# A mixture-of-experts decoder layer on one core: the last chunk's route rewritten, its gather split by columns, the embedding placed in experts 1 to 3

## The diff under test

Chunk 1's router multiplies with the turned rows as the stationary side, so its logits come out by rows, accumulated over eight products, with no copy and no second product; chunks 0 and 2 keep theirs. In all chunks the mask of the top four comes from a replacement of the four greatest values (the list of eight is filled with a large pad) and one comparison, in place of index, cast, comparison and sum. The matrix that counts earlier rows has -16384 on its diagonal, so that the count of a chosen expert needs no correction by the row's own mask. ScalarE makes the one-hots of chunks 0 and 2 for expert 0. The gather for expert 0 is done in two column halves, in two banks, each copied as it ends. `turned(0)` stands ahead of the split of the places, and `spread_places(0)` goes from ahead of expert 0 into it, behind k = 2. The embedding of chunk 1 (one part ahead of the gather, one ahead of expert 0, two inside it) goes to k = 1 and 3 of experts 1 and 2, that of the samples from expert 1 to expert 3. One late weight unit is loaded by ScalarE's queue in expert 3. The diff, cut to its core:

```diff
+        FIRST_PLACES = {0: EARLY_PLACES[:, 0:EXPERTS], 2: EARLY_PLACES[:, EXPERTS:], 1: bank[3][:, EXPERTS:2 * EXPERTS]}
+        GATHER_PARTS = (bank[2][:, 0:256], bank[7][:, 0:256])
...
             for n in range(SLOTS, UNITS * STEP, 2):
                 sp.wait_ge(sem("units_used"), n - SLOTS + 2)
                 load_next(n)
-                if n == SLOTS + 18:
-                    sp.wait_ge(sem("ple_ps"), 3)
-                    load_late(1)
...
+            def router_last(ks, done):
+
+                pe.wait_ge(sem("x1T_done"), done)
+                for k in ks:
+                    last = pe.matmul(logits_bank[1][:, P:P + EXPERTS], x1T[:, k, P:2 * P], wrout[:, k, :],
+                                     start=(k == 0), stop=(k == KD - 1))
+                if ks[-1] == KD - 1:
+                    last.then_inc(sem("logits_ps"), 1)
...
-            def gather_chunk(c):
+            def gather_part(c, part_):
 
                 m = CHUNKS[c][1]
                 for h in range(2):
-                    last = pe.matmul(bank[2][BLOCK * h:BLOCK * (h + 1), :], onehot[0:m, c, 0:BLOCK],
-                                     xtok[0:m, c, 512 * h:512 * h + 512], start=(c == 0), stop=(c == 1))
+                    at = 512 * h + 256 * part_
+                    last = pe.matmul(GATHER_PARTS[part_][BLOCK * h:BLOCK * (h + 1), :], onehot[0:m, c, 0:BLOCK],
+                                     xtok[0:m, c, at:at + 256], start=(c == 0), stop=(c == 1))
                 return last
...
-            keep_dense(1)
+            router_last((0, 1), 4)
             turn_quarter(0)
+            router_last((2,), 4)
             turn_quarter(1)
-            pe.matmul(bank[3][:, 0:3 * EXPERTS], ones16[0:1, :], far_row, start=True, stop=False)
-            count_places(0, (1,))
-            count_places(2, (1,))
-            router(1, 6)
-            keep_dense(2)
-            logit_rows(2)
-            keep_dense(1)
+            router_last((3,), 4)
+            router_last((4, 5), 5)
+            router_last((6, 7), 6)
+            pe.matmul(bank[3][:, EXPERTS:2 * EXPERTS], ones16[0:1, :], far_row[:, 0:EXPERTS], start=True, stop=False)
+            count_places(0)
+            count_places(2)
             pe.wait_ge(sem("ln1_ready"), 4)
-            pe.wait_ge(sem("onehot_ready"), 1)
-            gather_chunk(0)
-            gather_chunk(2)
+            pe.wait_ge(sem("early_hot"), 3)
+            gather_part(0, 0)
+            gather_part(0, 1)
             pe.wait_ge(sem("mask_ready"), 3)
-            count_places(1, ()).then_inc(sem("pos_ps"), 1)
-            pe.wait_ge(sem("ple_in"), 16)
-            early_embedding(0, (0,))
+            count_places(1).then_inc(sem("pos_ps"), 1)
+            pe.wait_ge(sem("early_hot"), 5)
+            gather_part(2, 0)
+            gather_part(2, 1)
...
-                    if opening and j == 0 and k in (1, 3):
-                        early_embedding(1, (k // 2,))
-                    if opening and j == 0 and k == 1:
-                        pe.wait_ge(sem("ple_done"), 1)
+                    if opening and j == 0 and k == 2:
+                        pe.wait_ge(sem("places_split"), 1)
+                        spread_places(0)
+                    if opening and j in (1, 2) and k in (1, 3):
+                        if (j, k) == (1, 1):
+                            pe.wait_ge(sem("ple_in"), 16)
+                        early_embedding(j - 1, (k // 2,))
...
-                        if opening and j == 1:
-                            pe.wait_ge(sem("hotT_done"), 2)
+                        if opening and j == 3:
+                            pe.wait_ge(sem("hotT_done"), 4)
                             early_samples()
...
+            pe.wait_ge(sem("ln1_ready"), 5)
+            pe.wait_ge(sem("onehot_ready"), 3)
+            gather_part(1, 0).then_inc(sem("gathered"), 1)
             pe.wait_ge(sem("ln1_ready"), 6)
-            pe.wait_ge(sem("onehot_ready"), 2)
-            gather_chunk(1).then_inc(sem("gathered"), 1)
+            gather_part(1, 1).then_inc(sem("gathered"), 1)
+            pe.wait_ge(sem("xg_copied"), 2)
+            turn_gathered()
             turn_places()
-            pe.wait_ge(sem("xg_copied"), 1)
-            turn_gathered()
-            pe.wait_ge(sem("places_split"), 1)
-            pe.wait_ge(sem("onehot_ready"), 3)
-            spread_places(0)
-            early_embedding(0, (1,))
...
-            step(dve.tensor_copy(before16, cst[:, C_BEFORE:C_BEFORE + P]))
+            step(STT(before16, ident, -FAR, cst[:, C_BEFORE:C_BEFORE + P], ALU.mult, ALU.add))
...
                 dve.wait_ge(sem("logits_ps"), i + 1)
-                step(STT(logits[0:n, c, :], logits_bank[c][0:n, P:P + EXPERTS], row_rstd[c][0:n, :], row_term[0:n, c, :],
-                         ALU.mult, ALU.add))
-                step(dve.max(top[0:n, c, :], logits[0:n, c, :]))
-                step(dve.max_index(idx8[0:n, :], top[0:n, c, :], logits[0:n, c, :]))
-                step(dve.tensor_copy(idx4[0:n, :], idx8[0:n, 0:TOPK]))
-                step(TT(oh4[0:n], cst[0:n, C_EXP:C_EXP + EXPERTS].unsqueeze(1).to_broadcast([n, TOPK, EXPERTS]),
-                        idx4[0:n, :].unsqueeze(2).to_broadcast([n, TOPK, EXPERTS]), ALU.is_equal))
-                with nc.allow_low_precision(reason="a sum of zeros and at most one one"):
-                    step(dve.tensor_reduce(mask[0:n, c, :], oh4[0:n].rearrange("p k e -> p e k"), AX.X, ALU.add),
-                         "mask_ready")
+                dve.wait_ge(sem("row_mv"), i + 1)
+                step(STT(row_term[0:n, c, :], row_terms[0:n, 0:EXPERTS], row_mv[c][0:n, 0:1],
+                         logits_bank[c][0:n, P:P + EXPERTS], ALU.mult, ALU.add))
+                if c == 1:
+                    dve.wait_ge(sem("row_rstd"), i + 1)
+                    step(dve.reciprocal(row_rstd[c][0:n, :], row_rstd[c][0:n, :]), "ln1_scale")
+                step(STT(logits[0:n, c, :], row_term[0:n, c, :], row_rstd[c][0:n, :],
+                         row_terms[0:n, EXPERTS:2 * EXPERTS], ALU.mult, ALU.add))
+                step(dve.max(top[0:n, c, :], padded[0:n, c, :]))
+                step(dve.match_replace(others[0:n, :], top[0:n, c, :], padded[0:n, c, :], -PAD))
+                step(TS(mask[0:n, c, :], others[0:n, 0:EXPERTS], -PAD, None, ALU.is_equal), "mask_ready")
...
-            dve.wait_ge(sem("pos_ps"), 1)
-            place_rows(0)
-            place_rows(2)
-            ln1_scale(2, 1)
-            dve.wait_ge(sem("dve_chain"), counts["dve_chain"])
-            more(first_hot(0))
-            more(first_hot(2), "onehot_ready")
             route(2)
 
             dve.wait_ge(sem("pos_ps"), 2)
-            place_rows(1)
-            dve.wait_ge(sem("dve_chain"), counts["dve_chain"])
-            first_hot(1).then_inc(sem("onehot_ready"), 1)
+            TT(onehot[:, 1], cst[:, C_SLOT:C_SLOT + BLOCK], FIRST_PLACES[1][:, 0:1].to_broadcast([P, BLOCK]), ALU.is_equal)\
+              .then_inc(sem("onehot_ready"), 1)
+            step(dve.tensor_copy(first[:, 1], FIRST_PLACES[1]))
+            dve.wait_ge(sem("early_hot"), 1)
...
-            one_hot(None, 0)
 
             def begin_sum(dst, c, name):
 
                 n = CHUNKS[c][1]
                 step(STT(dst, xtok[0:n, c, :], ALPHA, ln1_row[0:n, :], ALU.mult, ALU.mult), name)
 
+            dve.wait_ge(sem("small_out"), 16 * SMALL_OUTS)
+            turned(0)
...
             dve.wait_ge(sem("pos_ps"), 3)
             step(dve.tensor_copy(place_parts, bank[3][0:2 * EXPERTS, 0:TOK]))
             lower = slice(EXPERTS, 2 * EXPERTS)
             step(TT(place_parts[lower, :], bank[3][lower, 0:TOK], place_parts[lower, :], ALU.subtract), "places_split")
-            dve.wait_ge(sem("small_out"), 16 * SMALL_OUTS)
-            turned(0)
...
+            def early_hot(c, seen):
+
+                hot = onehot[:, c]
+                act.wait_ge(sem("early_hot"), seen)
+                act.activation(hot, cst[:, C_SLOT:C_SLOT + BLOCK], ACT.Abs, bias=pos_table[:, c, 0:1], scale=-1.0)\
+                   .then_inc(sem("early_hot"), 1)
+                act.wait_ge(sem("early_hot"), seen + 1)
+                act.activation(hot, hot, ACT.Relu, bias=ones[:, 0:1], scale=-1.0).then_inc(sem("early_hot"), 1)
+
+            act.wait_ge(sem("pos_ps"), 1)
+            act.copy(pos_table[:, 0:3:2, 0:EXPERTS], EARLY_PLACES.rearrange("p (c e) -> p c e", c=2))\
+               .then_inc(sem("early_hot"), 1)
+            early_hot(0, 1)
             turned_quarter(0)
             turned_quarter(1)
             ln1_root(2, 1)
-            parts_out(2)
+            early_hot(2, 3)
...
+            for part_ in range(2):
+                act.wait_ge(sem("gathered"), part_ + 1)
+                act.copy(hist_mix[:, 256 * part_:256 * part_ + 256], GATHER_PARTS[part_]).then_inc(sem("xg_copied"), 1)
             warm = stat[:, 57:58]
-            embedded_early(0)
...
-                if j == 0:
```

(86 more changed lines are left out.)

## The computation

```python
D_MODEL = 1024; SEQ = 256; DEC_BATCH = 8; N_EXPERTS = 32; TOP_K = 4; D_FF = 1024; PLE_DIM = 256
# x: 256 prompt rows and 8 sample rows, float32; all 264 share the weights

x1 = layer_norm(DN_ALPHA * x + mix, ln1_g, ln1_b)          # mix: pooling and mLSTM heads @ w_out
logits = x1 @ w_router + b_router
top_v, top_e = lax.top_k(logits, TOP_K)
gates = jax.nn.softmax(top_v, axis=-1)
# for each chosen expert e of a row:
h = xb @ w1[e] + b1[e]                                      # w1[e]: 1024 x 2048
glu = jnp.minimum(h[:, ::2], 7.0)
lin = jnp.clip(h[:, 1::2], -7.0, 7.0)
out = (glu * sigmoid(1.702 * glu) * (lin + 1)) @ w2[e] + b2[e]   # w2[e]: 1024 x 1024
ff += out * gate
x2 = layer_norm(DN_ALPHA * x1 + ff, ln2_g, ln2_b)
y = x2 + jax.nn.sigmoid(x2 @ w_ple_gate) * (p @ w_ple)      # p @ w_ple is the embedding
```

## The kernel as it stood

| what | us |
|---|---|
| median of 3 runs | 1104.93 |
| the profiled execution's own time | 1105.6 |
| its span | 1103.8 |
| TensorE busy in the span | 1077.7 (98%) |
| VectorE busy | 436.8 (40%) |
| ScalarE busy | 159.5 (14%) |
| DMA from 200 to 300 us | 430 GB/s, busy share 1.01 |
| DMA from 146 to 152 and from 152 to 158 us | 306 GB/s each |
| share of "DMA ring<-in_w_mlp" in the chain that ended last | 19% |

### One profiled run, no edit

How to read it: one execution, slowest core, us unless ns; L and a number is a source line. 1 busy time by engine, 2 the same in 40 slices (tenths; PEclk the granted TensorE clock), 3 DMA queues, 4 the chain that set the end, 5 groups by cost and what they waited for, 6 DMA issues and landing times.

```text
span 1103.8 us, 14800 instructions
## 1 busy us (share of the span) xinstructions
PE 1077.7 (98%) x5616; PEld 425.9 (39%) x5616; DVE 436.8 (40%) x1109; ACT 159.5 (14%) x306; POOL 78.9 (7%) x107
## 2 busy tenths in 40 slices
PE   9999999999999999999999999999999999999998
PEld 7786433333333333333333333333333333333344
DVE  1648663333333333333333333333333333333345
ACT  1532341100000000000000000000000000000033
POOL 0747420000000000000000000000000000000000
PEclk9999999999999999999999999999999999999999
DMA  9989989999999999999999999999999999999961
GB/s 319 267 313 399 287 352 395 428 436 428 429 432 435 423 433 433 433 427 435 433 429 432 433 433 427 432 433 433 428 433 435 426 431 433 432 423 428 425 243 40
DMA packets 41027, 440.69 MB, mean 399 GB/s; under 512 B 8816, under 2 KB 16236, under 8 KB 25653
## 3 DMA queue, kind: packets, MB, share of 16 engines
q1 hardware_dynamic: 39945, 439.00, 95.4%
q0 software_dynamic: 368, 0.57, 0.2%
q10 hardware_dynamic: 676, 0.59, 0.2%
HBM read 436.61 MB, written 3.77 MB: 399 GB/s over the span
## 4 chain that ended last, share of the span: by engine, by line
PE 65%; DMA 20%; DVE 9%; issue 2%; POOL 2%; ACT 1%; DVEq 0%; SPq 0%; ACTq 0%; POOLq 0%
PE bank L1024 27%; DMA ring<-in_w_mlp 19%; PE bank L1104 16%; PE bank L971 4%; PE bank L605 3%; DVE proj L1663 3%; PE bank L1184 3%; PE bank L784 3%; DVE proj L1660 2%; DVE proj L1658 2%; PE bank L1085 1%; PE bank L984 1%; POOL ring L2141 1%; PE bank L1019 1%; PE bank L977 1%
## 5 line engine op out<-in xcount | busy, mean ns | idle before, releaser
L1024 PE MATMUL bank<-ring,proj 128*64 128x512 f32 x2024 | 461.5, 597 | 9.0 <-DMA ring<-in_w_mlp 9.0
L1624 DVE SCALAR_TENSOR_TENSOR xT<-bank,proj,xT 128x512 f32<-128x512 f32 x128 | 90.2, 746 | 428.3 <-PE bank L971 427.1
L1024 PEld LDWEIGHTS bank<-ring,proj 128*64 128x64 f32 x2024 | 137.6, 136 | 288.9 <-issue 263.0
L1104 PE MATMUL bank<-ring,pool_side 128*64 128x512 f32 x1024 | 226.8, 595 | 0.4 <-ACT pool_side L1993 0.4
L1104 PEld LDWEIGHTS bank<-ring,pool_side 128*64 128x64 f32 x1024 | 71.7, 137 | 133.3 <-issue 130.4
L1987 ACT ACTIVATE proj<-proj 128x256 f32<-128x256 f32 x64 | 26.7, 417 | 527.5 <-DVE proj L1657 527.5
L1615 DVE TENSOR_SCALAR proj<-bank,ln_rows_of_fours 128x64 f32<-128x64 f32 x256 | 67.4, 335 | 24.8 <-PE bank L984 24.8
L971 PE MATMUL bank<-mixT 64*128 64x512 f32 x264 | 74.5, 641 | 0.5 <-ACT mixT L1996 0.5
L605 PE MATMUL bank<-xT,ring 128*128 128x264 f32 x320 | 74.3, 388 | 0.3 <-ACT proj L1809 0.3
L605 PEld LDWEIGHTS bank<-xT,ring 128*128 128x128 f32 x320 | 59.9, 190 | 12.3 <-issue 1.6
L950 PE MATMUL bank<-xreg,proj 128*64 128x512 f32 x248 | 58.5, 592 | 0.0
(11 more groups left out here) (371 smaller groups left out, 634.6 us busy)
## 6 DMA issues: line engine op xcount, KB each, us to landing
ring<-in_w_mlp SPq DMA_DIRECT2D x77, 4096.0 KB, 27.6
ring<-in_w_mlp SPq DMA_DIRECT2D x36, 2048.0 KB, 14.9
ring<-in_w_in SPq DMA_DIRECT2D x9, 1024.0 KB, 14.9
ring<-in_w_out SPq DMA_DIRECT2D x4, 1024.0 KB, 8.8
ring<-in_w_ple_gate SPq DMA_DIRECT2D x4, 1024.0 KB, 26.9
xreg<-in_x_prompt SPq DMA_DIRECT2D x4, 512.0 KB, 4.1
ring<-q_row SPq DMA_DIRECT2D x1, 2048.0 KB, 7.0
ring<-k_row SPq DMA_DIRECT2D x1, 2048.0 KB, 7.3
```

Source lines behind the costliest of these rows:

```text
L1024: last = pe.matmul(first_bank(t, q), xgT[:, k % 4, k // 4, :], first_columns(rows_, t, q), start=False, stop=(k == KD - 1))
L1104: last = pe.matmul(bank[4][BLOCK * h:BLOCK * (h + 1), :], aT[:, m, BLOCK * t:BLOCK * (t + 1)], w[:, k % 2, 512 * h:512 * h + 512], start=F ...
L1624: ins = STT(total[:, c, s], ins_bank[h][:, :], gate_table[:, c, bass.ds(n, 1)], total[:, c, s], ALU.mult, ALU.add)
```

## Expected

From 200 us on the weight transfers, at 430 GB/s, were taken to bound the kernel. Expert 0's delay of 3.4 us plus 2.3 us of idle transfers made +5.7 us, so 1110.6 us, range 1105.5 to 1113.0.

## On the chip

Slower: a run takes 1.1% more time than it did.

The changed kernel takes 1118.39 us, the median of 4 runs (1114.61 to 1118.91), against 1104.86 us (4 runs, 1104.67 to 1105.64). The ratio is 1.0111, 95% interval 1.0099 to 1.0123: slower by 13.5 us. Three of the four executions took 1118.19 to 1118.91 us at a mean granted clock of 0.991 or 0.992, one took 1114.61 at 0.997; the profile is of the one at 1118.91.

What follows compares the result with a forecast made beforehand.

Steps and rivals of the forecast that it cites:

- the delay of expert 0's second layer: Expert 0: its activation, second layer and first freed pair come about 3.4 us later.
- The transfers bound the kernel, and the end moves with the last time that they wait for slots.: From 200 us on: 29.2 us of transfers per expert against about 28 of TensorE; the last slot wait is near 175.
- The route gets shorter, and products start at 146.8 us in place of 148.6.: Route into expert 0: mask 1.2 us earlier; with the halved gather and embedding gone, first products 1.8 us earlier.
- The one-hot waits for three k and one combine, 6.8 us from the first products.: Expert 0: VectorE's turned one-hot waits for the spread behind k = 2, starting at 153.6 us, 3.6 us later.
- The embedding in experts 1 and 2 costs 2.3 us.: Experts 1 and 2: two embedding products each leave the transfers idle another 1.1 us per expert, 2.3 in all.
- The strongest way to the other side: One-hot's wait hidden, transfer backlog covers the embedding; only the 1.8 us earlier start counts, giving 1103.1 us.

Runs made afterwards that it cites:

- the best kernel: The changed kernel with the spread behind k = 0, filler in the route and chunk 1's embedding back in expert 0: 1106.71 us.

## Looking back

### Why the prediction was right in its direction and wrong in its size

The forecast was 1110.6 us, 1105.5 to 1113.0; measured were 1118.39. The direction was right, the range was not. The step that failed is the delay of expert 0's second layer, forecast at 3.4 us and measured at 10.1: the forecast had TensorE's clock at its higher level throughout, and it fell to half in the route and again in the new wait.

The main cause, for about half of the 13.5 us, is the move of one small matmul, the spread of the places, from ahead of expert 0 to behind its k = 2. In the kernel before, that move alone gave 1112.09 us in place of 1104.91; in the changed kernel, putting it behind k = 0 gave 1111.68 in place of 1118.39. The 0.28 us matmul feeds VectorE's turned one-hot, which stands in the middle of a fixed list of work, 7.2 us ahead of the first accumulate in both kernels; the one-hot started at 157.73 us in place of 150.01, the first accumulate at 164.96 in place of 157.23, and TensorE waited 6.87 us for it.

Two other causes were measured. TensorE's clock fell to half in the route, after the filler matmuls had been taken out; with five such matmuls put in, the kernel took 1114.68 us in place of 1118.39. And the embedding moved from ahead of and inside expert 0 into experts 1 and 2; with the spread behind k = 0 and the filler in, putting it into expert 0 changed 1112.05 us to 1106.71. The three do not add up one by one, since they meet in the same wait. The last 1.7 us to the kernel before stay open.

Step by step:

- *The transfers bound the kernel, and the end moves with the last time that they wait for slots.* Right. What the transfers missed against the kernel before is the length of the change: from 152 to 190 us they moved 257 GB/s in place of 369, from 240 to 250 us 272 in place of 424, which at 430 GB/s is 9.9 and 3.5 us, and the span grew by 13.3. In the six other kernels measured the same sum gives the change of the span within 0.6 us. A handy mark is the first load of four units (1 MB each; up to there they are loaded in pairs), issued when expert 2 ends: over all eight kernels it moved from 235.82 us by -0.3 to +13.3 us, and the spans followed it within 1.0 us. It is a mark and not always the place: with the spread alone moved in the kernel before, it came 7.49 us later and the transfers did not idle there (441 GB/s from 240 to 250 us), as they had missed theirs before 190 us. The Trainium skill, in "DMA: Bandwidth & Descriptors", section "Where 436 GB/s comes from", has a ceiling of about 435 GB/s for what the DMA engines move through the SBUF ports; this trace agrees, with 430 to 432 GB/s in the long stretches from 310 us on. The same section puts transfers between HBM and SBUF lower, at about 358 GB/s for a core; here the profile of the kernel before has 436.61 MB read from HBM, and the weights come at 430 to 432 GB/s; the measurement decides.
- *The route gets shorter, and products start at 146.8 us in place of 148.6.* This step failed. They started at 150.19. The mask was complete at 142.59 us, only 0.17 earlier where 1.2 was forecast, and the clock of TensorE fell to half between 141 and 142 us, so that the gather, the turning and the first products ran slow until past 151. With five 128-column matmuls put back into the route the clock stayed at 1.00, the products started at 147.83, and the kernel took 1114.68 us. With the spread behind k = 0 as well they started at 146.95, close to the forecast, but by luck in the terms: the mask gave 0.5 us (142.27 in place of 142.76) and the way from the mask to the products 1.1 (4.68 us in place of 5.82), where 1.2 and 0.6 had been forecast.
- *The one-hot waits for three k and one combine, 6.8 us from the first products.* Right in mechanism, 7.54 us in size, as the first products ran at the lower clock: 150.19 + 7.54 = 157.73.
- *Expert 0's second layer comes 3.4 us later.* This is the step that took the time out of the range: it came 10.1 us later (181.81 against 171.73), which is 6.7 of the 7.8 us by which the time missed the forecast. Of the 6.7 us beyond the forecast, 3.4 are the products that began at 150.19 and not 146.8, 0.7 the longer way from them to the one-hot, and 2.8 (together 6.9, 0.2 too many) what the clock took behind the wait: one combine took 2.08 us in place of 1.13 and the 16 records after it 5.49 in place of 3.65. The forecast delayed each item by the same amount and put the clock at nothing, both in the route and behind the new wait.
- *The embedding in experts 1 and 2 costs 2.3 us.* Right in mechanism, small in size. The experts took 30.10 and 30.09 us, as forecast (30.2), but the forecast counted only what lies above the transfers' 29.1 us. The first load of four waits for the end of expert 2, and this end moved by the whole growth of the two, 3.2 us (60.2 us in place of 28.97 + 27.98). The transfers missed 3.5 us from 240 to 250 us, and with these products cut to 8 columns, beside the spread behind k = 0 and the filler, the time fell by 3.35 us (1112.05 to 1108.70).

The terms do not add up by themselves. With the spread behind k = 0 the filler in the route brought nothing (1111.68 and 1112.05 us): TensorE came early to the second combine, waited 3.00 us, and lost 3.1 us to the clock; without the filler it waited 2.23 us and lost 1.65. Only with the embedding back in expert 0, which fills this wait, did the time return to 1106.71 us, with expert 2 ending within 0.3 us of when it did before. The first load of four after the full change came 13.31 us late; 10.1 us stand at expert 0's second layer and the other 3.2 between there and the end of expert 2.

The strongest way to the other side, an earlier start of 1.8 us that nothing takes back, did not come about: in the best kernel, with products at 146.83 us, the first load of four still was only 0.29 us earlier. There the lead went into expert 0, which held two more of the embedding's products (2.0 us) and the spread with its wait (0.8 us), so that TensorE came to its second combine at 159.75 us against 158.87. Without these products it would have waited: VectorE's list set the first accumulate at 157.52 us, against 157.23 before.

### What to carry to other kernels

Before a small producer is moved to where its engine seems to have room, look at who reads it: if the reader stands in the middle of another engine's full list, the delay reaches everything behind it. Count a new wait of TensorE with what it does to the clock afterwards, and do not take products out of a stretch whose wait they fill. Where transfers bound the kernel through a ring, add up stretch by stretch what they move less than before: divided by their full rate this was the change of the span. A load that waits for more free slots than the one before it is where a later end of TensorE's work shows at once.

### What was not expected of the hardware

The clock fell to half while TensorE's records left no gap. From 138 to 141 us of the changed kernel the busy share was 3.00 of 3.00 us, with router products of 32 columns and transposes of 128; between 141 and 142 us the granted clock went from 1.00 to 0.50, and it came back between 151 and 152. Adding five products of 128 columns in that stretch kept it at 1.00 in the run where they were all that was added. The moment of the fall is not fixed by the code: with the same route and the spread behind k = 0, the profiled execution lost the clock at about 144 us (0.98 from 143 to 144, 0.50 from 144 to 149). The Trainium skill, in "TensorE: Matmul & The Clock Gate", section "HAM oscillation — how this bites in real kernels", describes the other case, a clock that falls in a wait so that the next work starts cold; this trace agrees: it fell within the 6.87 us wait, was 0.50 when the work came back at 166.42 us, and was at 1.00 again from 173.

With the spread behind k = 0, TensorE came back from a wait of 2.23 us at 160.73; the granted clock, still 1.00 until then, was 0.52 from 161 to 162 and 1.00 again from 165. So this short wait already cost something: combine and 16 records took 1.65 us more than their 1.13 and 3.65. The cost does not follow the length of the wait. It was 3.1 us behind 3.00 us of waiting, 1.8 behind 5.82 (the spread moved in the kernel before: 2.08 and 4.46), and 2.8 and 3.1 behind 6.87 (without and with the filler). It is about half of the stretch that TensorE worked at the lower level: behind the 3.00 us the clock was back between 165 and 166 us, some 6 us after the work came back at 159.11; behind the 5.82 us between 168 and 169, some 4 us after 164.86; in the changed kernel between 172 and 173, some 6 us after 166.42. What sets the moment of its return stays open.
